# Unread TensorE products taken out, and the first gate of the mLSTM layer computed by halves of the tokens

### What is the reference?

```python
def mlstm_mixer(x, w_in, conv_w, conv_b, w_q, w_k, w_v, w_ig, b_ig, w_fg, b_fg, g_out, skip, w_out):
    B, S, _ = x.shape
    xm, z = jnp.split(x @ w_in, 2, axis=-1)
    xc = jax.nn.silu(causal_depthwise_conv(xm, conv_w, conv_b))
    ...
def grouped_moe(x, router_w, router_b, w_gate, w_up, w_down):
    scores = jax.nn.sigmoid((x @ router_w).astype(jnp.float32))
    sel = (scores + router_b.astype(jnp.float32)).reshape(B, S, N_GROUPS, EXPERTS_PER_GROUP)
    top_vals, top_idx = lax.top_k(sel, TOP_K)
    ...
    for e in range(N_EXPERTS):
        h = jax.nn.silu(x @ w_gate[e]) * (x @ w_up[e])
        y = y + gate[..., e:e + 1] * (h @ w_down[e])
    return y
...
    for i in range(DEPTH):
        ...
        x = layer_norm(DN_ALPHA * x + y, ln_g[i, 0], ln_b[i, 0])
        y = grouped_moe(x, router_w, router_b, w_gate[i], w_up[i], w_down[i])
        x = layer_norm(DN_ALPHA * x + y, ln_g[i, 1], ln_b[i, 1])
```

### What does the change do?

All five runs of `unread` go, and with them the wait for `x_part0` in the router. `first_inner` goes too. In its place the high x high products of the first 128 channels for token tile 0 (eight, 128 columns wide) stand before `turn_x(1, 1)`. After it TensorE waits for both parts of the turned x, then runs the other two products of tile 0 (sixteen of 128 columns), and then all three for tile 1 (twenty-four of 128 columns). All further channels are computed as before, 256 columns wide.

```diff
--- before.py
+++ after.py
@@ -1487,11 +1487,6 @@
                 if t:
                     pe.wait_ge(sem("xT_by_dve"), XT_BY_DVE[n] + 1)
 
-            def unread(count, out_bank):
-
-                for _ in range(count):
-                    mm(out_bank[:, :], ident_bf[:, :], E.parts[:, 0, 0, 0:512], start=True, stop=True)
-
             def moe(layer):
                 s = f"moe{layer}_"
                 if layer == 0:
@@ -1525,8 +1520,6 @@
                 last.then_inc(sem("scores"), 1)
                 start_sum(1, 1)
 
-                pe.wait_ge(sem("x_part0"), layer * TC + 1)
-                unread(14, bank[5])
                 pe.wait_ge(sem("mask_ready"), layer + 1)
                 mm(bank[7][:, 0:16], before_bf[:, :], E.mask[:, 0], start=True, stop=True)
                 mm(bank[7][:, 16:32], before_bf[:, :], E.mask[:, 1], start=True, stop=False)
@@ -1628,45 +1621,45 @@
             moe(0)
 
 
-            unread(16, bank[6])
             turn_x(1, 0)
 
-            def inner(i, out_bank):
+            def inner(i, out_bank, tokens=slice(0, S), made=False):
 
                 landed, hi, lo = m_weights(i)
                 hi, lo = (w.rearrange("p (k n) -> p k n", k=DC) for w in (hi, lo))
                 pe.wait_ge(sem("w_lo"), i + 1)
                 for k in range(DC):
-                    mm(out_bank[:, 0:S], hi[:, k], xT_hi[:, k], start=(k == 0), stop=False, skip_group_check=True)
-                    mm(out_bank[:, 0:S], hi[:, k], xT_lo[:, k], start=False, stop=False, skip_group_check=True)
-                    last = mm(out_bank[:, 0:S], lo[:, k], xT_hi[:, k], start=False, stop=(k == DC - 1),
-                              skip_group_check=True)
+                    if not made:
+                        mm(out_bank[:, tokens], hi[:, k], xT_hi[:, k, tokens], start=(k == 0), stop=False,
+                           skip_group_check=True)
+                    mm(out_bank[:, tokens], hi[:, k], xT_lo[:, k, tokens], start=False, stop=False,
+                       skip_group_check=True)
+                    last = mm(out_bank[:, tokens], lo[:, k], xT_hi[:, k, tokens], start=False,
+                              stop=(k == DC - 1), skip_group_check=True)
                 return last
 
-            def first_inner(out_bank):
-
-                landed, hi, lo = m_weights(0)
-                hi, lo = (w.rearrange("p (k n) -> p k n", k=DC) for w in (hi, lo))
-                pe.wait_ge(sem("xT_by_act"), XT_BY_ACT[2])
-                pe.wait_ge(sem("w_lo"), 1)
+            def leading_product(i, out_bank, tokens):
+
+                hi = m_weights(i)[1].rearrange("p (k n) -> p k n", k=DC)
+                pe.wait_ge(sem("w_hi"), i + 1)
                 for k in range(DC):
-                    mm(out_bank[:, 0:S], hi[:, k], xT_hi[:, k], start=(k == 0), stop=False, skip_group_check=True)
-                    mm(out_bank[:, 0:S], lo[:, k], xT_hi[:, k], start=False, stop=False, skip_group_check=True)
-                pe.wait_ge(sem("xT_by_dve"), XT_BY_DVE[2])
-                for k in range(DC):
-                    last = mm(out_bank[:, 0:S], hi[:, k], xT_lo[:, k], start=False, stop=(k == DC - 1),
-                              skip_group_check=True)
-                return last
-
-            unread(8, bank[6])
+                    mm(out_bank[:, tokens], hi[:, k], xT_hi[:, k, tokens], start=(k == 0), stop=False,
+                       skip_group_check=True)
+
+
+            pe.wait_ge(sem("xT_by_act"), XT_BY_ACT[1] + 2)
+            leading_product(0, bank[0], slice(0, P))
             turn_x(1, 1)
-            unread(8, bank[6])
+            pe.wait_ge(sem("xT_by_act"), XT_BY_ACT[2])
+            pe.wait_ge(sem("xT_by_dve"), XT_BY_DVE[2])
 
             for i in range(IC + 3):
                 if i < IC:
                     if i >= 2:
                         pe.wait_ge(sem("xm_ready"), i - 1)
-                    (inner(i, bank[i % 2]) if i else first_inner(bank[0])).then_inc(sem("inner_made"), 1)
+                    if i == 0:
+                        inner(0, bank[0], slice(0, P), made=True)
+                    inner(i, bank[i % 2], slice(P, S) if i == 0 else slice(0, S)).then_inc(sem("inner_made"), 1)
                 if 2 <= i <= IC + 1:
                     c = i - 2
                     pe.wait_ge(sem("w3_made"), c + 1)
```

### What does the profiler show before the change?

How to read it: one execution, slowest core, us unless ns; L and a number is a source line. 1 busy time by engine, 2 the same in 40 slices (tenths; PEclk the granted TensorE clock), 3 DMA queues, 4 the chain that set the end, 5 groups by cost and what they waited for, 6 DMA issues and landing times.

```text
span 797.4 us, 11626 instructions
## 1 busy us (share of the span) xinstructions
PE 761.8 (96%) x4524; PEld 451.0 (57%) x4524; DVE 314.4 (39%) x639; ACT 215.4 (27%) x361; POOL 67.5 (8%) x99
## 2 busy tenths in 40 slices
PE   6999999999999999999999999979899999999994
PEld 2768454444344434469999997757444344434441
DVE  1426163211121112168775578876511121112114
ACT  0324041101110111065553665331401110111013
POOL 3130031000000000041221000001200000000000
PEclk9999999999999999999999999999999999999998
DMA  8955553999999999994331433049699999999991
GB/s 329 415 225 242 194 229 153 423 420 421 420 421 422 421 421 422 422 417 150 115 117 55 162 126 136 1 178 386 249 423 420 421 420 421 422 422 421 422 398 53
DMA packets 35593, 245.91 MB, mean 308 GB/s; under 512 B 4320, under 2 KB 5088, under 8 KB 7008
## 3 DMA queue, kind: packets, MB, share of 16 engines
q1 hardware_dynamic: 35552, 245.36, 75.7%
HBM read 244.29 MB, written 1.05 MB: 308 GB/s over the span
## 4 chain that ended last, share of the span: by engine, by line
PE 87%; DVE 7%; ACT 2%; issue 1%; DMA 1%; SPq 1%; DVEq 0%; ACTq 0%
PE bank L1582 28%; PE bank L1612 14%; PE bank L1542 6%; PE bank L1560 4%; PE bank L1415 3%; PE bank L1640 3%; PE bank L1641 3%; PE bank L1642 3%; PE bank L1403 2%; PE bank L1780 2%; PE bank L1781 2%; PE bank L1782 2%; PE bank L1429 1%; PE bank L1359 1%; DMA ring<-in_mla_in 1%
## 5 line engine op out<-in xcount | busy, mean ns | idle before, releaser
L1582 PE MATMUL bank<-ring,arena 128*64 128x512 f32 x768 | 168.4, 594 | 0.6 <-issue 0.6
L1582 PEld LDWEIGHTS bank<-ring,arena 128*64 128x64 f32 x768 | 54.4, 137 | 107.4 <-issue 104.4
L1144 DVE TENSOR_TENSOR arena<-arena,bank 128x512 f32<-128x512 f32 x16 | 11.0, 687 | 216.3 <-ACT arena L742 216.3
L1612 PE MATMUL bank<-ring,arena 128*64 128x512 f32 x384 | 85.0, 595 | 0.0
L1642 PE MATMUL bank<-xT_r,w_lo 128*128 128x256 f32 x248 | 70.6, 285 | 0.0
L742 ACT ACTIVATE arena<-bank 128x512 f32<-128x512 f32 x16 | 9.6, 598 | 206.9 <-PE bank L1582 206.9
L1542 PE MATMUL bank<-arena 128*128 128x128 bf16 x864 | 55.9, 221 | 2.1 <-DVE arena L1089 2.1
L1582 PE MATMUL bank<-arena 128*64 128x512 f32 x256 | 56.5, 594 | 0.0
L1612 PEld LDWEIGHTS bank<-ring,arena 128*64 128x64 f32 x384 | 26.5, 137 | 49.2 <-issue 48.0
L1542 PEld LDWEIGHTS bank<-arena 128*128 128x128 bf16 x864 | 52.9, 99 | 2.6 <-issue 2.2
L1640 PE MATMUL bank<-xT_r,w_hi 128*128 128x256 f32 x168 | 49.7, 296 | 0.0
(11 more groups left out here) (299 smaller groups left out, 1172.1 us busy)
## 6 DMA issues: line engine op xcount, KB each, us to landing
ring<-in_moe SPq DMA_DIRECT2D x144, 1024.0 KB, 15.8
arena<-in_moe SPq DMA_DIRECT2D x48, 1024.0 KB, 18.4
ring<-in_mlstm SPq DMA_DIRECT2D x24, 1024.0 KB, 4.8
ring<-in_mla_o SPq DMA_DIRECT2D x1, 4096.0 KB, 24.7
ln_gb<-in_ln SPq DMA_DIRECT2D x4, 1024.0 KB, 10.2
ring<-in_mla_ukv SPq DMA_DIRECT2D x1, 2048.0 KB, 15.5
ring<-in_mla_in SPq DMA_DIRECT2D x3, 576.0 KB, 8.5
ring<-in_mla_uq SPq DMA_DIRECT2D x1, 1536.0 KB, 11.1
```

The lines of the kernel that those rows point to most:

```text
L1582: last = mm(bank[4 + m][side[e], :], E.xg[:, k, side[e]], w[:, m, e], start=(k == 0), stop=(k == DC - 1), skip_group_check=True)
L1612: last = mm(bank[5 - half][side[e], :], E.hT[:, f, side[e]], w[:, ff, e], start=(f == 0), stop=(f == FC - 1), skip_group_check=True)
```

### How long did it take before?

| what | value |
|---|---|
| three timed runs | 799.16, 799.42, 797.42 us; median 799.16 us |
| the profiled execution | 799.16 us; its span 797.4 us |
| mean granted clock of TensorE | 0.989 |
| TensorE (PE) busy | 761.8 us, 96% of the span |
| weight load (PEld), VectorE (DVE), ScalarE (ACT), GpSimd (POOL) busy | 451.0, 314.4, 215.4, 67.5 us |
| chain that ended last | PE 87%, DVE 7%, ACT 2% |
| products of `unread` (L1493) | 60 products, median 379 ns each |

### What did the forecast say?

TensorE was taken to bound both MoE stages and the mLSTM products. Router, mLSTM clock, wait (+0.3 us) and narrow-product terms gave +6 or +12 us together, less where stalls overlap; likeliest +7 us, 806 us, range 801 to 812.5.

### What happened to the run time?

Change in run time: +1.7%.

The changed kernel takes 811.08 us (median of 4 runs, 810.52 to 813.07) against 798.29 us of the kernel before (4 runs beside it, 796.95 to 799.42). The ratio is 1.0171, with a 95% interval of 1.0148 to 1.0194: 12.8 us slower by the medians. The profiled span went from 797.4 to 809.2 us, and the mean granted clock from 0.989 to 0.971.

The account below looks back on a forecast made before the run.

Parts of the forecast that it names:

- taking them out frees nothing: Router and LayerNorm before the mLSTM products: unread products only fill TensorE's waits; removal frees nothing on the path, leaves it idle.
- Routers: MoE 0: low stretch about 1 us earlier, +0.5 us; MoE 1: gather and some first expert products at low clock, +1.5 us.
- the price of that gap: Ahead of the first gather: about 2 us gap, then clock 0.72 over 6 us; gather 4.18 us against 2.88 us.
- The price of a 128-column product: First mLSTM gate, 40 narrow products after the wait: 0.12 us each, +1.9 us, or 0.24 us each; about equal chances.
- the branch of 0.24 us: First mLSTM gate: narrow products at plain float32 price, the 40 take 9.6 us, +6.7 us; about equal chance with 0.12 us.
- The clock at the mLSTM start: Before the first mLSTM transposes: 4.2 us idle and short gaps put transposes and first products at low clock, +2 us.

### Why the forecast of a slowdown was right, and its largest clock term too small

The forecast was 806 us, 801 to 812.5, by lower clocks in the gaps left by the unread products and by more, narrower products. Measured were 811.08 us against 798.29 us, ratio 1.0171 (1.0148 to 1.0194).

**The main cause.** Without the unread products TensorE waits 4.1 us idle for VectorE at the end of MoE 0, and its granted clock falls to 0.50 (1.2 GHz). The products that come next are of 128 columns, and while they ran the clock did not rise: it stayed at 0.50 for about 20 us, 346 to 366 us, and rose some 3 us after the first 256-column product. This loss needs both parts of the change, as the start of the mLSTM layer shows, measured from its first transposes to the last products of `gate_qk`, in one trace of each kernel:

| | first gate 256 wide | first gate in 128-column products |
|---|---|---|
| with unread products | 82.6 us (kernel before) | 84.5 us (total ratio 1.0005, 0.9978 to 1.0032) |
| without | 84.3 us (total ratio 1.0048, 1.0024 to 1.0072) | 91.8 us (changed kernel, total ratio 1.0171) |

Each part alone costs under 2 us in this stretch, the two together 9.2 us. A second trace with the same mLSTM code as the kernel before gave 82.60 against 82.59 us. With a second gate in narrow form too, still without unread products, the clock stayed low for 88 narrow products, the stretch took 99.4 us and the total ratio was 1.0241.

**That the unread products held the clock, and that taking them out frees nothing: right.** TensorE's wait for the router's mask grew from 0.75 to 3.77 us in each MoE, and nothing started earlier for it. In three traces with the routers' unread products the second MoE's gather took 2.88 us; in four without them it took 4.32 to 5.28 us.

**Routers, forecast +0.5 us in the first MoE and +1.5 us in the second: the first met in part by chance, the second too small.** Between the traces they cost 0.6 and 2.5 us. The second MoE's gather went from 2.88 to 5.28 us, all of it at the low clock, where 1.3 us had been allowed for the gather. For the first MoE the forecast had read a low clock behind a gap of about 2 us as the price of that gap. But with the same unread products and the same waits, in the kernel with the narrow gate and the unread products, this gather ran at full clock, 2.88 in place of 4.18 us. The trace of the kernel before happened to be low there already, so that little was left to lose; against the other trace the gather lost 2.2 us (5.06 us). With only the router's unread products taken out the kernel took 803.19 us, ratio 1.0042 (1.0016 to 1.0068).

**The price of a 128-column product, forecast as 0.12 or 0.24 us at equal chances: 0.112 us at full clock** in the kernel that had both the narrow gate and the unread products. The 40 took 4.49 us, against 3.06 us for the old gate, so +1.4 us for the narrow form; the branch of 0.24 us (+6.7 us) was wrong. The step of 0.21 us in the changed kernel is the same product at half the clock: the products of 256 columns behind it, still at half the clock, have that step too.

**The clock at the mLSTM start, forecast +2 us: the step that failed.** I had taken it that the clock comes back a few us after the engine is busy again, as it did in the gather. That holds for wide products: with them and no unread products the stretch lost 1.8 us. Behind the same gap the narrow stream lost 7.3 us to the clock (91.77 less the 84.46 us of the same products with the unread ones in): 1.7 us before the first product behind the second transposes, 4.1 us in the first gate (8.56 against 4.49 us), 1.5 us behind it. The first of these comes from the place of the eight early products, ahead of the second transposes: at the low clock but without them the time from the first transposes to the gate was 5.63 us, as in the kernel before (5.67 us), with them 7.79 us. The forecast treated the gap and the narrow products as two terms to be added, and the largest term was that they act together.

**The sum.** With the right price of a narrow product the forecast's terms gave +6 us; 12.8 us were measured. That the range still held the time is luck: the wrong price of the narrow product had widened it upward by about as much as the clock term lacked.

The Trainium skill, "TensorE: Matmul & The Clock Gate", section "What's actually happening", says that the clock goes between 1.2 and 2.4 GHz by how busy TensorE has recently been. The two levels and the fall after idleness agree with this case, 0.50 and 1.00. The rise does not follow from the busy time as the profile counts it: in the changed kernel the engine was busy 4.00 of 4.00 us from 358 to 362 us and again from 362 to 366 us, both at 0.50. Here the measurement decides.

What stays open: why the narrow stream does not lift the clock. It is no rule for 128 columns as such: the clock also came back within a gather of bf16 products of 128 columns (the second MoE's, in the kernel without unread products and with the wide gate: 0.50 at its start, 1.00 at its end, 4.32 us in all). Their step at the low clock is about 0.11 us (5.28 us for 48), against 0.213 us of the 128-column fp32r products. Nothing was run that separates the type from the step.

### What carries over to other kernels?

Work that fills a wait can be doing a job: before taking unread products out, read the granted clock behind each gap and the kind of product that comes next. Where a gap cannot be filled, put the wide products first behind it; without the unread products, the wide gate in place of the narrow one was worth 7.4 us of a loss of 9.2 us at the mLSTM start. Two clock costs should not be added as if each had its own price: test one with the other in place. And a low clock seen once behind a gap is not yet the price of that gap: look at the same place in a second trace.

### What did the runs show of the hardware that was not expected?

- A stream of fp32r products of 128 columns, busy without a gap, left the clock at 0.50 for 8.6 us and, when it was made longer, for 18.8 us; 256-column ones brought it up in 3 to 4 us, with the same step of 0.213 us (three traces: 3.1, 3.9 and 4.3 us after the first wide product).
- A narrow stream of the same kind, begun at 1.00, ran 15.2 us (136 products) without a fall.
- The same code behind the same waits does not always meet the same clock: the first MoE's gather with its unread products took 4.18 us in one trace and 2.88 us in two others.
- An fp32r product costs nearly as much with 128 columns as with 256: 0.112 against 0.12 us at full clock, 0.213 us for both at half. The records of their weight loads (128x128) last 0.19 us at full clock and 0.33 us at half, and overlap. The Trainium skill, "TensorE: Matmul & The Clock Gate", section "LDWEIGHTS (loading the stationary operand)", gives the time of a load in ns as its number of columns divided by 1.2; for 128 columns that makes an estimate of 107 ns. That is near the narrow step at full clock, but the records here are longer, and at half clock the step is twice that; the measurement decides, and no run here separates the load from the product.
